# The order of three kinds of TensorE work inside one step of the attention loop

**Trace summary.** The page is one execution under the profiler, slowest core; times in us unless marked ns, Lnnn a source line. Parts: engine busy times, 40 slices in busy tenths (PEclk is TensorE's granted clock), DMA queues, the critical chain, the costliest instruction groups (busy, mean ns, idle before and its releaser), DMA issues.

```text
span 1507.2 us, 20742 instructions; the slowest of 8 cores (1501.5 to 1507.2 us)
## 1 busy us (share of the span) xinstructions
PE 1299.0 (86%) x6208; PEld 527.2 (35%) x6208; DVE 650.4 (43%) x870; ACT 978.8 (65%) x1243; POOL 279.3 (19%) x315
## 2 busy tenths in 40 slices
PE   2899788757277779999999899999889999999995
PEld 1455443212022223333333333333333333344442
DVE  2588474798952222322215332321633312365226
ACT  4445644887999997776657777656778776433214
POOL 1465344212002202000112200001220001140014
PEclk9999899978599999999999999999999999999998
DMA  8523238999910051222321242422113242336431
GB/s 218 94 45 54 43 43 112 112 109 110 112 20 0 16 180 60 88 85 85 112 84 57 81 122 85 151 102 84 56 47 129 84 140 84 112 122 198 163 140 56
DMA packets 45160, 143.07 MB, mean 95 GB/s; under 512 B 13440, under 2 KB 22784, under 8 KB 34176
## 3 DMA queue, kind: packets, MB, share of 16 engines
q1 hardware_dynamic: 32480, 110.29, 21.8%
q0 software_dynamic: 12576, 31.46, 17.4%
HBM read 164.81 MB, written 29.36 MB: 129 GB/s over the span
## 4 chain that ended last, share of the span: by engine, by line
PE 67%; ACT 15%; issue 8%; DVE 7%; DMA 1%; POOL 1%; DVEq 0%; ACTq 0%; POOLq 0%
PE ps L605 67%; ACT PT L905 8%; ACT lr L905 2%; ACT L912 1%; ACT la L905 1%; DMA xT<-xT 1%; DVE H L1195 1%; POOL wbf L517 1%; ACT sqx L905 0%; DVE gz L1189 0%; ACT li L905 0%; DVE dg L1192 0%; ACT y L905 0%; DVE qn L1189 0%; ACT sst L905 0%
## 5 line engine op out<-in xcount | busy, mean ns | idle before, releaser
L905 ACT ACTIVATE PT<-ps,misc 128x1024 bf16<-128x1024 f32 x512 | 538.0, 1112 | 114.9 <-PE ps L605 114.6
L605 PE MATMUL ps<-PT,VX 128*128 128x512 bf16 x1024 | 270.9, 388 | 7.1 <-DVE y L1404 7.1
L605 PE MATMUL ps<-AT,ring 128*128 128x512 bf16 x1024 | 234.6, 382 | 0.0
L605 PE MATMUL ps<-QT,KT 64*128 64x512 bf16 x1024 | 172.7, 387 | 70.5 <-ACT PT L905 64.8
L605 PE MATMUL ps<-hb,ring 128*128 128x512 bf16 x960 | 223.2, 379 | 1.0 <-DVE gz L1189 1.0
L1189 DVE TENSOR_TENSOR AT<-rl 128x512 bf16<-128x512 f32 x128 | 88.1, 689 | 229.2 <-ACT rl L905 229.2
L1189 DVE TENSOR_TENSOR gz<-ps,rr 128x512 f32<-128x512 f32 x64 | 44.2, 691 | 286.0 <-PE ps L605 283.9
L435 POOL TENSOR_TENSOR sqh<-H 128x512 bf16<-128x512 f32 x72 | 74.8, 1039 | 404.9 <-DVE H L1189 329.0
L605 PEld LDWEIGHTS ps<-AT,ring 128*128 128x128 bf16 x1024 | 100.9, 98 | 123.0 <-issue 3.8
L905 ACT ACTIVATE rl<-ps 128x512 f32<-128x512 f32 x128 | 76.4, 596 | 103.4 <-PE ps L605 98.7
L605 PEld LDWEIGHTS ps<-PT,VX 128*128 128x128 bf16 x1024 | 80.1, 98 | 163.5 <-issue 104.4
(11 more groups left out here) (124 smaller groups left out, 1370.3 us busy)
## 6 DMA issues: line engine op xcount, KB each, us to landing
ring<-wbf SPq DMA_DIRECT2D x80, 1024.0 KB, 5.4
wbf<-wst POOLq DMA_DIRECT2D x20, 1024.0 KB, 98.5
xT<-xT POOLq DMA_DIRECT2D x8, 1024.0 KB, 8.6
H<-xT SPq DMA_DIRECT2D x4, 2048.0 KB, 15.0
out<-H SPq DMA_DIRECT2D x24, 256.0 KB, 8.8
wsq<-w_in SPq DMA_DIRECT2D x8, 384.0 KB, 5.9
wsf<-w_in SPq DMA_DIRECT2D x8, 256.0 KB, 7.9
wsg<-w_in SPq DMA_DIRECT2D x8, 256.0 KB, 9.4
```

The lines of the kernel that those rows point to most:

```text
L605: return e.matmul(out, lhsT=lhsT, rhs=rhs, start=start, stop=stop)
L905: return e.activation(out=out, in_=in_, func=func, **kw)
```

**Starting point.**

| | value |
|---|---|
| time, median of 3 runs | 1523.82 us (1512.43 to 1527.41) |
| time of the profiled execution | 1508.77 us |
| its span on the slowest core | 1507.2 us |
| TensorE matmul busy | 1299.0 us (86%) |
| ScalarE busy | 978.8 us (65%) |
| VectorE busy | 650.4 us (43%) |
| TensorE's part of the chain of work that ended last | 67% |
| ScalarE's part of that chain | 15% |
| exponentials, busy / mean of one | 538.0 us / 1112 ns (512 of them) |
| TensorE busy in 430 to 630 us | 163.52 of 200 us |
| TensorE busy in 630 to 800 us | 165.34 of 170 us |
| TensorE busy in 800 to 1290 us | 467.47 of 490 us |

**Reference program.**

```python
z = rms_norm(h, mix_norm) @ w_in
q, k, v, xr, xg = jnp.split(z, ...)
...
sc = jnp.einsum('bqhgd,bkhd->bhgqk', q_blk, k) * scale      # score products
pr = jax.nn.softmax(sc, axis=-1)
y_attn = jnp.einsum('bhgqk,bkhd->bqhgd', pr, v)             # products with values
...
h = h + concat(rms_norm(y_attn), rms_norm(y_lru)) @ w_out
h = h + jnp.square(jax.nn.relu(rms_norm(h) @ w_up)) @ w_down
gate = jax.nn.sigmoid(rms_norm(h) @ w_ple_gate)
h = h + gate * (p @ w_ple_proj)
return rms_norm(h, final_norm)
```

**Patch.** In each of the 256 steps TensorE does the units of `SLOTS[m]` ahead of the two products with values instead of behind them. Nothing else is altered: no other engine's program, no buffer, no semaphore.

```diff
@@ TensorE, the attention loop @@
                 if m + 1 < PAIRS:
                     qk(2 * m + 2)
                     qk(2 * m + 3)
-                pv(2 * m)
-                pv(2 * m + 1)
+
                 for u in SLOTS[m]:
                     if u[0] in todo:
                         todo[u[0]](*u[1:])
+                pv(2 * m)
+                pv(2 * m + 1)
             for u in LAST:
                 todo[u[0]](*u[1:])
```

**Estimate beforehand.** Beside attention TensorE was taken as the bound, with no work removed. Unit ends and short waits summed to 11 - 1 - 4 = +6 us; the forecast was 1530 us, range 1516 to 1543.

**Outcome.** The kernel now needs 1.4% more time.

| | before | after |
|---|---|---|
| median | 1518.12 us (1511.11 to 1527.41, 4 runs) | 1530.47 us (1529.4 to 1548.06, 4 runs) |
| ratio after / before | | 1.0137, 95% interval 1.0083 to 1.0191 |
| profiled execution | 1508.77 us | 1548.06 us |
| attention on core 3, first score product to last product with values | 401.4 to 1301.1 us | 398.4 to 1321.8 us |

A forecast was written before the change was run, and what follows sets the result against it.

The forecast's parts named there:

- In an ordinary step nothing is gained or lost: Ordinary steps beside attention: same matmuls in the other order, exponentials ready in both, so no change on TensorE.
- short waits that the earlier slot results would end: TensorE's short waits: ScalarE gets the slot's result 0.88 us sooner, which takes away a few, estimated at 4 us.
- At a unit's end the second score product waits some 2.2 us, which is 1.5 us more: At about 7 of 11 unit ends with slot work, copies and exponential follow in the open: +11 us.
- At the other four unit ends the old order already lost a wait for VectorE's copies; that goes, the new one comes: At 4 of 11 unit ends with slot work, old waits of 0.65 and 2.02 us are replaced: -1 us together.
- the step on ordinary steps: The claim that in ordinary steps TensorE neither gains nor loses, apart from a few short waits removed, 4 us.
- the sum: Unit ends and short waits beside attention together: 11 - 1 - 4 = +6 us.
- The chance of slower by over 1%: Whole kernel: slower by over 1% was given 0.23, beside 0.68 for within 1% and 0.09 for faster.

**Why the prediction was right in its mechanism and short in its size.**

The main cause of the measured 1.4%: at each unit's end with slot work, moving the last value products behind the slot makes ScalarE's two copies wait 1.84 us for them. The next exponential stands behind them, and the second score product waits 2.4 us instead of 0.7 or less. After many of these waits TensorE then runs for about 4 us at nearly half its clock. With the old order put back in the 16 last steps of the units alone the kernel took 1504.14 us (ratio 0.9938 to before), and with the new order in those 16 steps alone 1534.15 us (1.0127).

**In an ordinary step nothing is gained or lost.** Mostly right. With the old order kept at the unit ends and the new one elsewhere, plain units last 64.64 us against 64.64 to 64.72 before. The forecast took 4 us off all the same, for short waits that the earlier slot results would end. In these units that was worth nothing. In the three units ahead of them, after the first, second and third unit ends, where the slots hold four sums of squares of the recurrent group's result (steps 20, 28, 36 and 44), something of it shows: TensorE's waits for exponentials there fell from 27.8 to 26.3 us on core 3.

**At a unit's end the second score product waits some 2.2 us, which is 1.5 us more.** Right: the wait is 2.38 us. By the kernel whose waits were filled with matmuls, so that its clock did not fall there, a plain unit is 1.66 to 1.73 us longer than before. At seven such unit ends that is 11.9 us, where 11 was forecast. The Trainium skill, on the page "PSUM — Partial Sum Buffer", section "Engine vs sequencer instructions", says that ScalarE's queue is strict FIFO and that matmuls start in program order. The trace agrees: an exponential whose scores had been ready since 949.4 us started at 953.53, behind copies that had waited 1.84 us. With the copies put behind it the whole kernel took 1494.07 us (0.9859).

**At the other four unit ends the old order already lost a wait for VectorE's copies; that goes, the new one comes.** Right at the ends themselves. Two of these units last 65.37 and 65.36 us without falls of the clock, where the one that had no fall before lasted 65.22. The other two, in which one token block hands over to the next, were within 0.1 us of before on core 3 when the unit ends alone had the new order. But in the changed kernel these two became 2.67 and 2.58 us longer. There TensorE waits for `yan`, an input of the output projection. Before, the step's products with values ran ahead of that wait and used part of it; now they stand behind it. The longest such wait went from 1.8 to 2.6 us. With the old order at the unit ends alone put back, so that only ordinary steps have the new one, it was 2.72 us, and these two units stayed 2.11 and 1.23 us over before, at mean granted clocks of 0.95 and 0.97 where before had 1.00. With the new order at the unit ends alone it was 1.78 us. So it is the step on ordinary steps that fails here, in steps whose slot work itself waits.

**The step that failed: the sum had no term for the clock.** It counted only the waits. In the changed kernel 312 matmuls that took 63.92 us take 65.69 us in units whose mean granted clock is 0.97, and 64.00 us where it is 1.00. Filling the same waits with repeated matmuls brought the attention stage from 766.4 to 757.2 us on core 3 (fourth to sixteenth unit end), with no longer unit left among the plain ones. That is 9.2 us, or 35% of the stage's growth: six units 10.0 us shorter together, and one unit with a hand-over 0.9 us longer. The trace of the kernel before had held the warning one row behind the wait of 2.02 us for VectorE's copies that the forecast quoted, here beside an undisturbed group of the same size (timeline, core 1):
```profile
1002.95 3.62 PE L605 MATMUL ps<-AT,ring 128*128 128x512 bf16 x16
...
1014.04 5.30 PE L605 MATMUL ps<-AT,ring 128*128 128x512 bf16 x16
```
Sixteen equal matmuls cost 1.68 us more right behind a wait of 2.02 us. And at the first four unit ends, which have no slot work, the second score product had already waited 2.3 us in the kernel before. On core 3 the clock fell behind the second of these waits and not behind the other three:
```profile
490.21 0.39 PE L605 MATMUL ps<-QT,KT 64*128 64x512 bf16 x2 [2.27 <-ACT PT L905]
...
492.77 1.89 PE L605 MATMUL ps<-PT,VX 128*128 128x512 bf16 x4
```
Four such matmuls take 1.04 us elsewhere. A forecast that brings 2.4 us waits to 11 places should have carried 1.7 us for many of them. The Trainium skill, on the page "TensorE: Matmul & The Clock Gate", section "What's actually happening", says that "the default state is throttled, and activity releases the throttle"; the runs agree, in that matmuls in the wait kept the clock up.

The account on core 3, as far as it can be drawn up from the filled kernel (757.2 - 739.8 = 17.4 us without the falls it removes): seven plain unit ends 11.9 us, the other units 5.5 us, the falls of the clock 9.2 us, together 26.6 us. The 5.5 us hold falls of the clock too, which the filling did not reach: in the two units with a hand-over the same 274 and 242 matmuls take 2.8 us longer together than with the new order at the unit ends alone, where the clock stayed at 1.00. Two stretches outside became shorter. From the last unit's copies to the core's end it takes 200.6 us instead of 203.2, since 8 slot matmuls now stand ahead of these copies and one wait is 0.9 us shorter. The three units ahead take 110.2 us instead of 113.1: 1.5 us less of waits, the rest a fall of the clock that was not there this time (other cores of the changed kernel had falls there, and took 113.6 us). So from its first score product to its end core 3 grew by 26.6 - 2.6 - 2.9 = 21.1 us, against the 21 us (13 to 29) of the timed runs and the 6 us of the forecast sum.

**The predicted time.** 1530 us was forecast and 1530.47 us measured, and this agreement is luck: two errors cancelled. The sum of 6 us was laid on a median before of 1523.82 us from three runs. Over four runs that median is 1518.12 us, and in the set of runs beside the experiments it was 1512.84 us, 11 us lower than the base. The sum was short by 12 to 15 us. A sum of the right size, 21 us, on the forecast's base would have given 1545 us, outside the range of 1516 to 1543 us that did hold the measured time. The chance of slower by over 1%, 0.23, was too low: the ratio is 1.0137, though its interval (1.0083 to 1.0191) does not exclude under 1%.

**What to carry to other kernels.**

When work is moved on one engine, look for what another engine has queued in program order behind the thing that now comes late. Here the copies themselves had time, and the exponential behind them did not. Before a gap is put into a busy TensorE, read the clock and the length of the next matmuls behind gaps of that size which the trace already has: here each gap of about 2 us could cost 1.7 us more. In the changed kernel, moving ScalarE's copies one instruction down its program was worth more (1530 us and 1494 us, ratios 1.0137 and 0.9859 to before) than anything that the order on TensorE gave or took.

**What the runs showed of the hardware that was not expected.**

- A wait of TensorE of about 2.4 us was followed, 1 us or so after it had resumed, by about 4 us at a granted clock of 0.57 to 0.58 (about 1.7 us lost), but not every time. In the changed kernel it showed in 4 to 6 of the 9 comparable units on each of the eight cores, 36 of 72; in the kernel with the new order at the unit ends alone, whose waits are as long, in 7 of the 9 on each core. One and the same unit lasts 66.37 us on one core and 68.06 us on another, and nothing in between.
- Behind a wait of 2.02 us the clock fell on core 1 of the kernel before at 1014 us, but in the same unit on core 3 the granted clock stayed at 1.00. What decides it was not tried.
- Repeated score products of 64 rows, made in the same PSUM banks, were enough to keep the clock from falling behind the wait (in none of the same 72 units), and cost ScalarE and the following units nothing that shows: 66.37 us with them and 66.37 us without, where the clock held anyway.
